# Gated MLP's value projection in a mixing stage: float32 matmuls to three fp32r products from split weights

### Which function is being tuned?

```python
h = rms_norm(x, mix_norm[l])
uv, c_q, c_kv, k_rope, z, xbc, dt_raw, gates = jnp.split(h @ w_in[l], IN_OFFSETS, axis=-1)
y_a = gmlp_mixer(uv, ...)
...
def gmlp_mixer(uv, v_gain, w_s, b_s):
    u, v = jnp.split(jax.nn.gelu(uv, approximate=False), 2, axis=-1)
    v = rms_norm(v, v_gain).reshape(...)
    ...
    sp = jnp.einsum('gts,bcsgd->bctgd', w, v) + ...
    return u * sp.reshape(bsz, s, GM_WIDTH)
```

### Which lines change?

The weights of `v` enter the mixing stage's queue as four tiles, each of two blocks of 128 rows by 512 columns, between those of u and z. A new function forms v from them in three fp32r products per tile, into the same two banks, tile by tile; a new semaphore counts the tiles done. The tile numbers of z move up by four, and the calls of `high` on ScalarE are placed anew.

```diff
--- before.py
+++ after.py
@@ -297,6 +297,7 @@
         gate_ready = sem("gate_ready")
         hid_split = sem("hid_split")
         o_summed = sem("o_summed")
+        v_summed = sem("v_summed")
 
         w_hi_ready, w_lo_ready = ([sem(f"{name}_{part}_ready") for name in ("gate", "up", "down")]
                                   for part in ("hi", "lo"))
@@ -414,6 +415,8 @@
         def tile_done(phase, q):
 
             name, _, k, _, m = split[phase][1][q]
+            if "mix" in phase and k == 2:
+                return (v_summed, 3 * int(phase[-1]) + m + 1) if m < 3 else full(name[:-1] + str(TT - 1))
             if k == 2:
                 return o_summed, DC * int(phase[-1]) + q - (len(split[phase][1]) - DC) + 1
             return full(name)
@@ -421,10 +424,11 @@
         split["w_in"] = 0, [(f"w_in{m}", f"a_w_in{m // 4}", DC, 512, m % 4) for m in range(2 * DIC)]
         first = 2 * DIC
         for l in range(DEPTH):
-            tiles = [(f"m{l}.{tag}{m}", f"m{l}.{unit}", DC, cols, m % 4)
+            tiles = [(f"m{l}.{tag}{m}", f"m{l}.{unit}", 2 if tag == "v" else DC, cols, m % 4)
                      for tag, unit, cols, ms in (("cq", "cq", QR, range(3)), ("ckv", "ckv", KVR + ROPE, range(2)),
                                                  ("xbc", "xbc0", 512, range(4)), ("xbc", "xbc1", 512 + SH, range(4, 8)),
-                                                 ("u", "u", GMW, range(4)), ("z", "z", SI, range(4))) for m in ms]
+                                                 ("u", "u", GMW, range(4)), ("v", "v", GMW, range(4)),
+                                                 ("z", "z", SI, range(4))) for m in ms]
             split[f"mix{l}"] = first, tiles
             first += len(tiles)
             tiles = []
@@ -611,6 +615,27 @@
                                       w[:, a, :].bitcast(F32R), start=(k == n == 0), stop=(k == DC - 1 and n == 2),
                                       skip_group_check=True)
                 last.then_inc(o_summed, 1)
+
+            def v_products(l, first_q):
+
+                t, phase = f"m{l}.", f"mix{l}"
+                first = split[phase][0]
+                b = [fill(f"{t}v{i}") for i in range(TT)]
+                for m in range(4):
+                    q = first_q + m
+                    w_hi, w_lo = (part_tile(lo, phase, q) for lo in range(2))
+                    for n, (x, w) in enumerate(((x_hi, w_hi), (x_lo, w_hi), (x_hi, w_lo))):
+                        if n != 1:
+                            pe.wait_ge((wt_lo_ready if n else wt_hi_ready), first + q + 1)
+                        for a in range(2):
+                            k = 2 * m + a
+                            for i in range(TT):
+                                last = mm(b[i][:, 0:GMW], x[:, k, i * P:(i + 1) * P].bitcast(F32R),
+                                          w[:, a, :].bitcast(F32R), start=(k == n == 0), stop=(k == DC - 1 and n == 2))
+                                if m == 3 and n == 2 and a == 1:
+                                    filled(f"{t}v{i}", last)
+                    if m < 3:
+                        last.then_inc(v_summed, 1)
 
             def split_by(phase, q):
 
@@ -1315,10 +1340,9 @@
                 for m in range(4):
                     part_product(f"mix{l}", 13 + m, x_hi, x_lo)
                 split_by(f"mix{l}", 16)
-                w = unit("v", DC, GMW)
-                for i in range(TT):
-                    token_major(f"{t}v{i}", i, w, H, GMW)
-                used_by(f"{t}v1")
+                weights(f"{t}v", wait=False)
+                v_products(l, 17)
+                split_by(f"mix{l}", 20)
                 for name, src in (("qT", Qt), ("kT", Kt)):
                     pe.wait_ge(qkrot_ready.sem, qkrot_ready.upto("pe"))
                     for c in range(MH // 2):
@@ -1330,8 +1354,8 @@
                         filled(f"{t}{name}{c}", last)
                 weights(f"{t}z", wait=False)
                 for m in range(4):
-                    part_product(f"mix{l}", 17 + m, x_hi, x_lo)
-                split_by(f"mix{l}", 20)
+                    part_product(f"mix{l}", 21 + m, x_hi, x_lo)
+                split_by(f"mix{l}", 24)
 
                 pe.wait_ge(*drained(f"{t}wT"))
                 pe.wait_ge(vn_ready.sem, vn_ready.upto("pe"))
@@ -1812,8 +1836,12 @@
                     high(f"mix{l}", m + 15)
                     evac(f"{t}u{m}", us[:, m, :], func=ACT.Gelu)
                 softplus_tail(sm[:, 144:160], sm[:, 160:176])
+                for q in range(19, 21):
+                    high(f"mix{l}", q)
                 for i in range(TT):
                     evac(f"{t}v{i}", vn[:, i, :], bank_of(f"{t}v{i}")[:, :], ACT.Gelu)
+                for q in range(21, 23):
+                    high(f"mix{l}", q)
                 squares_of_v = SQ[:, 0:4, :].rearrange("p (i a) t -> p i (a t)", i=TT)
                 for i in range(TT):
                     act.wait_ge(*drained(f"{t}v{i}"))
@@ -1827,7 +1855,7 @@
                         evac(f"{t}{name}{c}", dst[0:QK, 2 * c:2 * c + 2, :],
                              bank_of(f"{t}{name}{c}")[0:QK, :].rearrange("p (h t) -> p h t", h=2))
                 for m in range(4):
-                    high(f"mix{l}", m + 19)
+                    high(f"mix{l}", m + 23)
                     evac(f"{t}z{m}", zs[:, m, :], func=ACT.Silu)
                 for m in range(8):
                     conv_silu(m, xv, "conv_b2", 8 * l + m)
```

### What did one profiled run look like?

The page is one execution under the profiler, slowest core; times in us unless marked ns, Lnnn a source line. Parts: engine busy times, 40 slices in busy tenths (PEclk is TensorE's granted clock), DMA queues, the critical chain, the costliest instruction groups (busy, mean ns, idle before and its releaser), DMA issues.

```text
span 2420.8 us, 33290 instructions
## 1 busy us (share of the span) xinstructions
PE 2277.3 (94%) x12894; PEld 1743.2 (72%) x12894; DVE 1247.5 (52%) x2278; ACT 949.8 (39%) x1702; POOL 113.8 (5%) x96
## 2 busy tenths in 40 slices
PE   6999998998999899979999889999999999899999
PEld 4877774444477444458878679888788886698887
DVE  4624535111322511157764666777677636666776
ACT  2532202111222211145443665554554446645553
POOL 1000000000000000000005200000000052000000
PEclk8999999999999999989999999999999999999999
DMA  9975439999821899946653424466566534154663
GB/s 353 320 238 211 156 116 407 428 430 428 310 105 70 370 428 430 428 142 208 187 180 135 147 70 174 132 208 187 151 209 183 193 107 174 36 176 139 209 182 95
DMA packets 310253, 535.63 MB, mean 221 GB/s; under 512 B 14894, under 2 KB 200944, under 8 KB 296304
## 3 DMA queue, kind: packets, MB, share of 16 engines
q1 hardware_dynamic: 309180, 532.61, 61.1%
q10 hardware_dynamic: 948, 1.28, 0.2%
HBM read 532.81 MB, written 1.05 MB: 221 GB/s over the span
## 4 chain that ended last, share of the span: by engine, by line
PE 83%; DVE 8%; ACT 3%; DMA 3%; issue 2%; SPq 1%; POOL 0%; ACTq 0%; DVEq 0%
PE bank L593 15%; PE bank L1045 14%; PE bank L874 13%; PE yacc L908 9%; PE bank L879 7%; PE bank L577 5%; PE yacc L788 2%; PE yacc L610 2%; PE bank L628 2%; PE bank L1260 1%; PE yacc L1057 1%; PE bank L657 1%; PE yacc L1204 1%; PE bank L985 1%; PE bank L750 1%
## 5 line engine op out<-in xcount | busy, mean ns | idle before, releaser
L1424 ACT ACTIVATE arena<-bank 128x256 f32<-128x256 f32 (+3 forms) x382 | 146.3, 407 | 588.1 <-PE bank L593 127.4
L874 PE MATMUL bank<-h_split,w_hi 128*128 128x512 f32 x1408 | 351.7, 392 | 0.0
L2316 DVE TENSOR_TENSOR w_lo<-wring,w_hi 128x1024 fp32r<-128x1024 f32 x264 | 307.4, 1219 | 10.7 <-ACT w_hi L1644 10.7
L1644 ACT ACTIVATE w_hi<-wring 128x1024 fp32r<-128x1024 f32 x264 | 277.4, 1056 | 49.0 <-PE yacc L908 49.0
L874 PEld LDWEIGHTS bank<-h_split,w_hi 128*128 128x128 f32 x1408 | 259.1, 189 | 49.8
L879 PEld LDWEIGHTS bank<-h_split,w_lo 128*128 128x128 f32 x1408 | 192.9, 191 | 19.1 <-DVE h_split L2358 4.5
L879 PE MATMUL bank<-h_split,w_lo 128*128 128x256 f32 x1408 | 199.1, 284 | 3.9 <-DVE h_split L2358 3.9
L2906 POOL TENSOR_TENSOR wx_lo<-wring,wx_hi 128x1024 fp32r<-128x1024 f32 x42 | 107.3, 2557 | 1935.5 <-ACT wx_hi L1464 1935.5
L1045 PE MATMUL bank<-wring,arena 128*64 128x512 f32 x768 | 172.3, 603 | 15.1 <-issue 7.9
L1045 PE MATMUL bank<-arena 128*64 128x512 f32 x672 | 171.5, 604 | 9.4 <-issue 5.5
L1656 ACT ACTIVATE H<-bank 128x256 f32<-128x256 f32 x176 | 67.2, 382 | 251.4 <-PE bank L879 250.4
(11 more groups left out here) (403 smaller groups left out, 3813.9 us busy)
## 6 DMA issues: line engine op xcount, KB each, us to landing
wring<-in_ffn_w_in SPq DMA_DIRECT2D x176, 512.0 KB
wring<-in_w_ada SPq DMA_DIRECT2D x28, 2048.0 KB
wring<-in_ffn_w_out SPq DMA_DIRECT2D x88, 512.0 KB
wring<-in_w_in SPq DMA_DIRECT2D x20, 2048.0 KB
wring<-in_moe_w_gate SPq DMA_DIRECT2D x16, 2048.0 KB, 21.8
wring<-in_moe_w_up SPq DMA_DIRECT2D x16, 2048.0 KB, 20.8
wring<-in_moe_w_down SPq DMA_DIRECT2D x16, 2048.0 KB, 22.3
arena<-in_moe_w_down SPq DMA_DIRECT2D x12, 2048.0 KB, 20.0
```

Of the source, the lines that this page charges most:

```text
L874: return mm(b[:, :], r(w_hi[:, j % 2, g, c * HB:(c + 1) * HB]), r(h_split[:, c, :, :].rearrange("p a t -> p (a t)")), start=start, stop=st ...
L1424: ins = f(dst, bank_of(name)[0:dst.shape[0], 0:T] if src is None else src, func, **kw)
L1644: f(w_hi[:, j % 2, part, :].bitcast(F32R), wring[:, u % WSLOTS, part * DC * HB:(part + 1) * DC * HB], ACT.Copy).then_inc(w_hi_ready[part], 1)
L2316: tt(w_lo[:, j % 2, part, :].bitcast(F32R), wring[:, (u0 + j) % WSLOTS, part * DC * HB:(part + 1) * DC * HB], w_hi[:, j % 2, part, :], ALU ...
```

### What were the times without the change?

| | before |
|---|---|
| time, median of 3 | 2422.51 us (2419.46 to 2423.87) |
| profiled execution | 2422.62 us, span 2420.8 us |
| TensorE matmul busy | 2277.3 us, 94% |
| VectorE busy | 1247.5 us, 52% |
| ScalarE busy | 949.8 us, 39% |
| GpSimd busy | 113.8 us, 5% |
| chain that ended last | TensorE 83%, VectorE 8%, ScalarE 3% |
| granted TensorE clock | 0.977 |

### What was predicted before the run?

TensorE was taken to set the mixing stage's pace, with ScalarE's program order behind it. Losses of 3.1, 0.5 and 2.1 us made 5.7 per layer, 11.4 in two layers: 2434 us, range 2428 to 2441.

### Faster or slower?

Change in run time: +0.55%.

| | before | after |
|---|---|---|
| time, median (4 runs each) | 2421.86 us (2419.46 to 2423.87) | 2436.9 us (2435.03 to 2437.64) |
| span of the profiled execution | 2420.8 us | 2434.7 us |
| v's first product to the first spatial product, first layer | 31.46 us | 39.22 us |
| the same, second layer | 32.99 us | 39.24 us |
| the rest of the span | 2356.35 us | 2356.24 us |

The changed kernel is slower: the ratio is put at 1.0055, with a 95% interval of 1.0043 to 1.0067; the two medians alone give 1.0062. The two stretches hold the whole difference of the spans: 7.76 + 6.25 = 14.01 us, where the spans differ by 13.9.

A forecast was written before the change was run, and what follows sets the result against it.

The forecast's parts named there:

- the 2.5 us per layer that the products save: v projection: 48 fp32r products take 11.2 us, 2.5 us less per layer if halves are ready; whole gain, about 2417.5 us.
- fp32r products are the shorter work: v projection on TensorE: 48 fp32r products at 0.233 us each take 11.2 us, against 13.9 us for 32 float32 passes.
- the high half of v2: ScalarE: it stands behind the softplus tail, waiting for VectorE until 1354.26, and comes at about 1355.5; v3's at 1356.6.
- v ends 3.1 us later: v projection: waiting for low halves at 1357.9 and 1360.3, v ends at about 1361.7, 3.1 us later instead of 2.5 earlier.
- The sum: v's end: 4 x 0.233 us left after v2's low half, 12 x 0.233 us for v3; 5.7 us per layer in all.
- a slower clock: TensorE after the new idle stretches: a slower clock could add some microseconds.
- the joint evictions and the two copies of z: Behind v: both banks full at once, 0.5 us; z0 and z1 high halves ahead of squares and evictions on ScalarE, 2.1 us.
- the second layer loses what the first does: Second mixing layer: built the same way, so 5.7 us per layer makes 11.4 us.
- nothing behind takes it back: Work behind the mixing stage's loss: nothing there has slack to take the 11.4 us back.

### Why was the prediction right on the side and the range, and short by 2.6 us in v's stretch?

**The main cause.** Predicted were 2434 us, measured 2436.9. The three fp32r products made v wait for copies of its weights, and in ScalarE's program order these copies, or else v's evictions, stand behind the softplus tail, two small functions for another branch of the stage, in which ScalarE waits 4.5 us for VectorE. Before, that wait was hidden behind 13.7 us of float32 passes that needed no other engine. On TensorE the stretch from v's first product to the first product of the spatial mix grew by 14.0 us in the two layers together. With the tail left out, the changed kernel's stretch fell by 4.05 and 3.90 us in the two layers (78.46 to 70.51 us in all), while in the kernel before the first layer's stays at 31.47 us for 31.46. That is 8 of the 14.0 us, and it holds what the slow clock behind the tail's gap cost v. The other 6 us stayed with the tail gone: the way from v's end to the transposes of k, with two more copies on ScalarE, was 2.15 us longer per layer (4.3 in all), and these transposes and z's first products at half clock cost 2.9 us, less 1.2 us by which v was then shorter than in float32. Of the 2.5 us per layer that the products save, 0.6 was left, as the rest went into waits for low halves.

**That fp32r products are the shorter work** (11.2 us for 48, against 13.7 us of float32 from the first start to the next instruction's): right. With the copies moved ahead of the tail v took 13.14 us, about 1.8 of it lost in front of low halves, so some 11.3 us of work.

**That the high half of v2, the third of v's four weight tiles, comes only after the tail**, 10.7 us after v's start: right, and within 0.1 us; v2's first product started 1354.41 - 1343.69 = 10.72 us after v's first, and 2.98 us of idle time before it were put down to ScalarE.

**That v ends 3.1 us later**: short. It ended 4.17 us later in both layers (17.90 us for 13.73). The sum had v2's low half as the last thing to wait for, so that the eight products before it, 1.86 us at the step of an unbroken row, would be done by then. Behind 3 us of idle time the granted clock was 0.52, and they took 3.45 us, 1.0 us beyond the low half's arrival. The 16 products behind them took 3.73 us, 0.233 each, as in the sum. With that gap filled by products that nobody reads, the clock was 1.00, the low half was waited for again, and v took 17.04 us, where the sum gives 16.9. The text had named a slower clock only as an addition to the range, and left it out of the sum.

**That the joint evictions and the two copies of z cost 2.6 us per layer**: a little over. From v's end to the first eviction of q it was 5.67 us for 3.54, so 2.1 us.

**That the second layer loses what the first does**: not quite. The first lost 7.76 us and the second 6.25, against 5.7 predicted for each. Behind the gap before the transposes of k the clock was at half in both layers after the change (3.27 us each); before, it was so in the second layer alone (1.84 and 3.27 us), so there this loss was not new. So the sum lacked 2 x 1.07 us in v and 1.4 us in the first layer's transposes, and had 0.5 us per layer too much for the evictions: the 2.6 us by which it is short are what two errors of opposite sign left. With both gaps filled by products that nobody reads, the clock stayed at 1.00 and the two stretches were 4.6 us shorter; 1.4 us of that the kernel before had lost as well, in its second layer. The Trainium skill, page "TensorE: Matmul & The Clock Gate", section "What's actually happening", gives two states of this clock, 1.2 and 2.4 GHz. The rows agree: 0.50 to 0.52 or 0.98 to 1.00 wherever a window holds one state.

**That nothing behind takes it back**: right. Outside the two stretches the profiled spans are 2356.35 us before and 2356.24 after.

**What was believed after the result, and fell**: that it is enough to copy v2 and v3 ahead of the tail. That gave v its 13.14 us and yet only 3.3 of the expected 9.6 us, as v's evictions then waited for the tail (2.3 us in the first layer). A wait in an in-order engine is not removed by moving work in front of it while other work on the chain stays behind.

**Left open**: a placing of the tail that keeps it and harms neither kernel was not tried, and leaving the tail out removes its table loads on ScalarE and its instructions on VectorE along with the wait.

### What carries over to other kernels?

A product that needs copies from another engine inherits all that stands ahead of these copies, and of its evictions, in that engine's program order: before a self-sufficient product is split, look for the waits that its length hides. Price the products behind a new gap by rows at either clock, and a moved wait by what remains behind it. When a whole time scatters by as much as the effect, read the stretch that the edit touches from each trace.

### What did the runs show of the hardware?

VectorE and GpSimd slow each other in these traces. The rotation, eight products of VectorE with two inputs in SBUF, took 1.71 us alone. In the changed kernel, where GpSimd worked on a low half for its first 2.2 us, it took 3.77; with the copies of v2 and v3 ahead of the tail, where GpSimd worked without a break for its first 7.2 us, it took 8.19. A low half took 2.4 us alone, and those of v0 and v1 in the changed kernel, beside VectorE's large products and the rotation, 3.3 and 3.9. Even an instruction of 128x16 stretches to the length of GpSimd's, as VectorE and GpSimd in the first layer of the changed kernel show (timelines):

```profile
1354.43 0.17 DVE L2587 SCALAR_TENSOR_TENSOR sm<-sm 128x16 f32<-128x16 f32 x1
1354.64 2.25 DVE L2589 TENSOR_TENSOR sm<-sm,alb 128x16 f32<-128x16 f32 x1
1356.93 2.30 DVE L2590 TENSOR_SCALAR sm<-sm 128x16 f32<-128x16 f32 x1
...
1354.44 4.76 POOL L2934 TENSOR_TENSOR wx_lo<-wring,wx_hi 128x1024 fp32r<-128x1024 f32 x2 [4.25 <-ACT wx_hi L1488]
```

The two small instructions of VectorE, 0.17 us each otherwise, fill the two low halves' 4.76 us almost to the end. The Trainium skill, page "SBUF — State Buffer", section "Who interferes with whom", says that a VectorE instruction with two inputs in SBUF contends with a GpSimd instruction that reads SBUF, and that the pair of ports which the two engines share is an exclusive lock. The first of the two instructions, with two inputs (`sm` and `alb`), agrees: 2.25 us for 0.17. The second reads one tile and took 2.30 us all the same; what held it is not shown.

The clock fell behind 2.34 us of idle time in one layer of the kernel before and not in the other, with the same work ahead of both, so the length of a gap alone does not tell in these rows whether it falls.
